# Token transposes moved ahead of the second modulation chunk in a fused trunk layer

## What was changed

The tokens and the identity matrix are loaded ahead of the first modulation chunk, and chunk 4 is loaded as soon as the last token transpose is done, ahead of the constants and of the second projection weight. TensorE transposes all eight token tiles behind the product of chunk 0 and ahead of that of chunk 2. ScalarE and VectorE evict them unmodulated, ScalarE the even ones and VectorE the odd ones; later the modulation is applied in place on `h1T` in SBUF, by VectorE for tiles 0 to 2 and ScalarE for tile 3 of each half. The product of chunk 4 moves from between the tails of the first two column pairs to before the job `zP1`. The two `spin` runs become 40 and 12 products long, from 22 and 44, and the PSUM slots of the first 17 jobs are assigned anew.

```diff
--- before.py
+++ after.py
@@ -96,8 +96,8 @@
 
 
 Z_PAIRS = ("xl", "c", "xs", "gl", "b", "uf")
-FRONT = [(n, 1) for n in ("ar0", "ar2", "ada_a0", "xt0", "xt1", "xt2", "xt3", "zP0", "ar1", "ar3", "zP4", "ada_a1",
-                          "xt4", "xt5", "xt6", "xt7", "zP1", "xlC", "xlD", "ar4", "cC", "cD", "l00r", "l00i", "ar5",
+FRONT = [(n, 1) for n in ("ar0", "xt0", "xt1", "xt2", "xt3", "xt4", "xt5", "xt6", "xt7", "ar2", "ada_a0", "zP0",
+                          "ar1", "ar3", "zP4", "ada_a1", "ar4", "zP1", "xlC", "xlD", "cC", "cD", "l00r", "l00i", "ar5",
                           "xsA", "xsB", "xsC", "xsD", "l01r", "l01i", "ar6", "glA", "glB", "glC", "glD", "ar7",
                           "bA", "bB", "l10r", "l10i", "bC", "bD", "ar8", "l11r", "l11i", "ufA", "ufB", "ar9",
                           "ufC", "ufD", "ar10", "fa0", "fa1", "fa2", "fa3", "fa4", "ada_b0", "fy0", "ar11", "fy1",
@@ -109,7 +109,8 @@
 JOB = {n: i for i, (n, _) in enumerate(FRONT)}
 
 
-EARLY = (0, 1, 2, 3, 0, 1, 2, 3, 0, 2, 1, 3, 0, 2, 1, 3)
+EARLY = (0, 1, 2, 3, 1, 2, 3, 1, 2, 0, 3, 1, 0, 3, 2, 1, 0)
+H1_VECTOR = (0, 1, 2)
 SLOT = [EARLY[i] if i < len(EARLY) else (i + 1) % 4 for i in range(len(FRONT))]
 
 
@@ -408,9 +409,9 @@
         s_asum = sem("modulation_summed")
         s_scond = sem("scond_ready")
         s_aact = sem("early_act")
-        s_sq1 = sem("x_squares")
+        s_sq1 = sem("x_squares_then_h1_by_scalar")
         s_rstd1 = sem("rstd1_ready")
-        s_xhat = sem("xhat_ready")
+        s_xhat = sem("xhat_then_h1_by_vector")
         s_mod1 = sem("mod1_ready")
         s_zm = sem("projection_inputs_mixed")
         s_xc = sem("xc_ready")
@@ -546,6 +547,14 @@
                 return copy(probT[p % 2][:, h % 2, t, :], psum[:, 2, 0:NT])
             return copy(probT_ctx[p % 2][:, h % 2, :], psum[:, 2, 0:NCTX])
 
+        def wait_h1(eng, half, k=None):
+
+            if k is None or k in H1_VECTOR:
+                done = len(H1_VECTOR) if k is None else H1_VECTOR.index(k) + 1
+                eng.wait_ge(s_xhat, TT + len(H1_VECTOR) * half + done)
+            if k is None or k not in H1_VECTOR:
+                eng.wait_ge(s_sq1, TT + half + 1)
+
         def wait_filled(eng, name):
             eng.wait_ge(filled, filled_count(name))
 
@@ -611,20 +620,20 @@
             sp.sem_inc(x_go, 1)
             load("cond", cond, a["cond"].rearrange("p (k n) -> p k n", n=2))
             load("cols", cols[:, :], a["cols"])
-            ring("ada0", a["w_ada"][0])
             load("x0", xtok[:, 0:3, :], x_dram[:, 0:3, :])
             load("x1", xtok[:, 3:TT, :], x_dram[:, 3:TT, :])
+            load("consts", consts[:, 0:P], a["consts"][:, 0:P])
+            ring("ada0", a["w_ada"][0])
             ring("ada2", a["w_ada"][2])
-            load("consts", consts[:, 0:P], a["consts"][:, 0:P])
             ring("win0", a["w_in"][0])
             ring("ada1", a["w_ada"][1])
             ring("ada3", a["w_ada"][3])
+            sp.wait_ge(filled, filled_count(f"xt{KD - 1}"))
+            ring("ada4", a["w_ada"][4])
             load("lruw", lruw, a["lruw"].rearrange("p (k n) -> p k n", k=8))
             sp.wait_ge(loaded["consts"], 16)
             load("consts", consts[:, P:NCONST], a["consts"][:, P:NCONST])
             ring("win1", a["w_in"][1])
-            sp.wait_ge(filled, filled_count(f"xt{KD - 1}"))
-            ring("ada4", a["w_ada"][4])
             ring("ada5", a["w_ada"][5])
             load("rows", rows[:, :], a["rows"])
             load("cache", ckvT[:, :, NT:KEYS], a["ckv_cache"].rearrange("p (k n) -> p k n", k=2))
@@ -837,16 +846,16 @@
                     mm(psum[:, slot, 896:896 + P], ones[:, :], ones[:, :], start=True, stop=True)
 
             pe.wait_ge(s_set, 1)
-            spin(22, 3)
+            spin(40, 3)
             pe.wait_ge(s_scond, 1)
             modulation(0)
-            spin(44, 3)
+            spin(12, 3)
+            pe.wait_ge(loaded["consts"], 16)
+            pe.wait_ge(s_xhat, TT)
+            for k in range(KD):
+                tokens_T(k)
             modulation(2)
-            pe.wait_ge(loaded["consts"], 16)
             modulation_T("ada_a0", (0, 2))
-            pe.wait_ge(s_xhat, TT)
-            for k in range(4):
-                tokens_T(k)
             lo_t, hi_t = slice(0, HT), slice(HT, NT)
             low, high = h1T[:, 0:HK, :], h1T[:, HK:KD, :]
 
@@ -865,7 +874,7 @@
                 x = {0: low[:, :, lo_t], 1: high[:, :, lo_t], 2: z_mix1, 3: z_diff, 5: z_mix2, 6: high[:, :, hi_t]}.get(n)
                 for k in range(HK):
                     if p < 2 and n in (0, 1):
-                        wait_drained(pe, f"xt{HK * n + k}")
+                        wait_h1(pe, n, k)
                     ins = mm(dst, w_n[:, k, :], z_mix0[:, k // 2, k % 2, :] if n == 4 else x[:, k, :],
                              start=(k == 0), stop=(k == HK - 1))
                 return ins
@@ -892,8 +901,7 @@
             modulation(3)
             z_product(1, 4, o[:, 512:512 + HT]).then_inc(filled, 1)
             modulation_T("ada_a1", (1, 3))
-            for k in range(4, KD):
-                tokens_T(k)
+            modulation(4)
 
             def lru_gates(d, j):
                 for x in range(2):
@@ -904,7 +912,6 @@
 
             z_job("zP1", (0, 1), (1, 1))
             z_tail(0)
-            modulation(4)
             z_tail(1)
             lru_gates(0, 0)
             modulation(5)
@@ -1447,12 +1454,15 @@
                     .then_inc(drain(f"ar{ch}"), 1)
 
             def modulate(k):
-                o = take(act, f"xt{k}")
-                A(h1T[:, k, 0:NLAT], o[:, 0:NLAT], ACT.Identity, bias=ada[:, k, 0:1], scale=mod1[:, k, 0:1])
-                A(h1T[:, k, NLAT:NT], o[:, NLAT:NT], ACT.Identity, bias=ada[:, k, 1:2],
-                  scale=mod1[:, k, 1:2]).then_inc(drain(f"xt{k}"), 1)
+                x = h1T[:, k, :]
+                wait_drained(act, f"xt{k}")
+                A(x[:, 0:NLAT], x[:, 0:NLAT], ACT.Identity, bias=ada[:, k, 0:1], scale=mod1[:, k, 0:1])
+                A(x[:, NLAT:NT], x[:, NLAT:NT], ACT.Identity, bias=ada[:, k, 1:2],
+                  scale=mod1[:, k, 1:2]).then_inc(s_sq1, 1)
 
             take_rows(0)
+            for k in range(0, KD, 2):
+                A(h1T[:, k, :], take(act, f"xt{k}")[:, 0:NT], ACT.Copy).then_inc(drain(f"xt{k}"), 1)
             take_rows(2)
             act.wait_ge(s_mod1, 1)
             def keep(name, *places):
@@ -1464,16 +1474,14 @@
                     ins = A(z_kept[p % 2][k], o[:, 512 * i:512 * i + HT], ACT.Copy)
                 ins.then_inc(drain(name), 1)
 
-            modulate(0)
-            modulate(2)
+            modulate(3)
             act.wait_ge(s_sq1, TT)
             keep("zP0", (0, 0), (1, 0))
             take_rows(1)
             take_rows(3)
             keep("zP4", (0, 1), (1, 1))
             act.wait_ge(s_mod1, 2)
-            modulate(4)
-            modulate(6)
+            modulate(7)
 
             def lru_act(n):
 
@@ -1788,11 +1796,15 @@
                 summed[0] += 1
                 dve.wait_ge(s_asum, summed[0])
 
+            for k in range(1, KD, 2):
+                v.tensor_copy(h1T[:, k, :], take(dve, f"xt{k}")[:, 0:NT]).then_inc(drain(f"xt{k}"), 1)
+
             def modulate(k):
-                o = take(dve, f"xt{k}")
-                v.tensor_scalar(h1T[:, k, 0:NLAT], o[:, 0:NLAT], mod1[:, k, 0:1], ada[:, k, 0:1], ALU.mult, ALU.add)
-                v.tensor_scalar(h1T[:, k, NLAT:NT], o[:, NLAT:NT], mod1[:, k, 1:2], ada[:, k, 1:2],
-                                ALU.mult, ALU.add).then_inc(drain(f"xt{k}"), 1)
+                x = h1T[:, k, :]
+                wait_drained(dve, f"xt{k}")
+                v.tensor_scalar(x[:, 0:NLAT], x[:, 0:NLAT], mod1[:, k, 0:1], ada[:, k, 0:1], ALU.mult, ALU.add)
+                v.tensor_scalar(x[:, NLAT:NT], x[:, NLAT:NT], mod1[:, k, 1:2], ada[:, k, 1:2],
+                                ALU.mult, ALU.add).then_inc(s_xhat, 1)
 
             early = ada[:, 0:16, :].rearrange("p (g m) c -> p g m c", g=2)
             early_b = spread(col("b_ada", 0, 16).rearrange("p (g m) -> p g m", g=2), 3, 2)
@@ -1802,12 +1814,12 @@
                                        in1=spread(col("g1", 4 * i, 4), 2, 2), op0=ALU.add,
                                        op1=ALU.mult).then_inc(s_mod1, 1)
                 dve.wait_ge(s_mod1, i + 1)
-                modulate(4 * i + 1)
-                modulate(4 * i + 3)
+                for k in H1_VECTOR:
+                    modulate(4 * i + k)
 
             lo_t, hi_t = slice(0, HT), slice(HT, NT)
             high4 = h1T[:, HK:KD, :].rearrange("p (a b) n -> p a b n", a=2)
-            wait_drained(dve, *[f"xt{k}" for k in range(HK, KD)])
+            wait_h1(dve, 1)
             dve.wait_ge(s_h1m, 1)
             wait_filled(dve, "ar1")
             v.tensor_tensor(z_mix1.rearrange("p (a b) n -> p a b n", a=2), high4[:, :, :, hi_t], z_mix0,
@@ -2486,7 +2498,7 @@
 
             z_mix(0, 0)
```

(2 more changed lines are left out.)

## What the kernel has to compute

```python
def rmsnorm(x, g):
    xf = x.astype(F32)
    y = xf * lax.rsqrt(jnp.mean(xf * xf, axis=-1, keepdims=True) + EPS)
    return (y * g.astype(F32)).astype(x.dtype)

def adaln(cond, w, b):
    m = jax.nn.silu(cond) @ w + b
    return jnp.split(m, 6, axis=-1)

def trunk_layer(x, mod, p, lru_h0, ctx_ckv, ctx_kr):
    sh1, sc1, g1, sh2, sc2, g2 = mod
    h = rmsnorm(x, p['norm1_g']) * (1 + sc1) + sh1
    mix, ctx_state = token_mixing(h, p, lru_h0, ctx_ckv, ctx_kr)   # first step: z = h @ p['w_in']
    x = x + g1 * mix
    h = rmsnorm(x, p['norm2_g']) * (1 + sc2) + sh2
    x = x + g2 * hier_moe(h, p)
    return x, ctx_state
```

## Where the time went without the edit

| | before |
|---|---|
| time, median of 3 runs (lowest to highest) | 1050.33 us (1050.26 to 1055.65) |
| time of the profiled execution | 1048.16 us |
| its span in the trace | 1046.3 us |
| TensorE matmul busy | 987.6 us, 94% of the span |
| VectorE busy | 515.8 us, 49% |
| ScalarE busy | 232.9 us, 22% |
| GpSimd busy | 264.7 us, 25% |
| chain that ended last, by engine | PE 80%, DMA 11%, DVE 3%, issue 2%, ACT 1% |

### One profiled run, no edit

One profiled execution on the slowest core, in us unless ns is written; L12 is line 12 of the kernel. 1 busy time (PEld: TensorE's weight loads), 2 busy tenths in 40 slices (PEclk: granted clock), 3 DMA queues, 4 the chain that ended last, 5 costly groups with the idle time before them and its releaser, 6 DMA issues.

```text
span 1046.3 us, 11771 instructions
## 1 busy us (share of the span) xinstructions
PE 987.6 (94%) x4340; PEld 588.9 (56%) x4340; DVE 515.8 (49%) x1018; ACT 232.9 (22%) x464; POOL 264.7 (25%) x268
## 2 busy tenths in 40 slices
PE   8999999999899999999999999999999998878785
PEld 7666566655555677777777777745574333322231
DVE  3478651246645345567667555537673322222223
ACT  3223430134545311111111111111111222111121
POOL 0333210112630223445365334200010211211201
PEclk9999999999999999999999999999999999998998
DMA  9844355000000371221312411274379999999995
GB/s 369 338 155 180 131 216 207 1 6 2 1 1 1 101 292 51 84 68 51 101 51 70 163 60 61 80 280 163 113 293 366 337 403 399 398 427 399 403 407 175
DMA packets 37770, 193.67 MB, mean 185 GB/s; under 512 B 7674, under 2 KB 12602, under 8 KB 27856
## 3 DMA queue, kind: packets, MB, share of 16 engines
q1 hardware_dynamic: 32944, 182.31, 45.3%
q0 software_dynamic: 4624, 10.06, 3.9%
q10 hardware_dynamic: 144, 0.52, 0.1%
HBM read 185.50 MB, written 14.09 MB: 191 GB/s over the span
## 4 chain that ended last, share of the span: by engine, by line
PE 80%; DMA 11%; DVE 3%; issue 2%; ACT 1%; SPq 1%; POOL 0%; POOLq 0%; DVEq 0%; ACTq 0%
PE psum L1113 23%; PE psum L1331 7%; PE psum L869 7%; PE psum L1147 7%; PE psum L1189 7%; DMA r_bv<-in_w_e 4%; PE psum L1347 4%; PE psum L963 3%; DMA r_w<-in_w_ada 3%; PE psum L1047 3%; DMA r_w<-in_w_e 2%; PE psum L1063 2%; PE psum L1074 2%; PE psum L992 2%; DMA r_w<-h_scratch,tab 2%
## 5 line engine op out<-in xcount | busy, mean ns | idle before, releaser
L1113 PE MATMUL psum<-r_h,r_w 128*128 128x320 f32 x512 | 143.6, 433 | 0.0
L2607 POOL TENSOR_TENSOR r_w<-r_w 128x512 f32<-128x512 f32 x64 | 84.6, 1330 | 221.8 <-PE psum L1113 155.6
L1113 PEld LDWEIGHTS psum<-r_h,r_w 128*128 128x128 f32 x512 | 97.1, 190 | 40.6 <-issue 0.3
L1113 PE MATMUL psum<-r_ys,r_w 128*128 128x320 f32 x384 | 111.2, 432 | 0.0
L1113 PEld LDWEIGHTS psum<-r_ys,r_w 128*128 128x128 f32 x384 | 73.0, 190 | 30.4
L1616 ACT ACTIVATE r_bv<-r_bv 128x320 f32<-128x320 f32 x64 | 30.1, 470 | 239.1 <-DVE r_bv L2144 239.1
L2635 POOL DMA_INDIRECT out_y<-r_bv,tab x17 | 26.8, 1576 | 201.8 <-DVE r_bv L2408 201.8
L1189 PE MATMUL psum<-r_w,r_bv 128*128 128x512 f32 x160 | 72.2, 597 | 0.0
L2153 DVE TENSOR_TENSOR r_t<-psum,r_t 128x320 f32<-128x320 f32 x112 | 52.3, 484 | 9.3 <-PE psum L1147 7.9
L2144 DVE TENSOR_TENSOR sqbuf<-psum,r_bv 128x320 f32<-128x320 f32 x32 | 15.7, 492 | 64.3 <-PE psum L1113 64.3
L2130 DVE SCALAR_TENSOR_TENSOR r_t<-r_bv,r_t 128x320 f32<-128x320 f32 x48 | 46.7, 974 | 1.2 <-ACT r_bv L1616 1.2
(11 more groups left out here) (461 smaller groups left out, 2009.3 us busy)
## 6 DMA issues: line engine op xcount, KB each, us to landing
r_a<-in_w_ada SPq DMA_DIRECT2D x8, 2048.0 KB, 8.7
r_w<-in_w_gate SPq DMA_DIRECT2D x32, 512.0 KB, 4.7
r_a<-in_w_e SPq DMA_DIRECT2D x6, 2048.0 KB, 31.4
r_c<-in_w_e SPq DMA_DIRECT2D x5, 2048.0 KB, 30.5
r_c<-in_w_e SPq DMA_DIRECT2D x8, 1024.0 KB, 34.8
r_w<-in_w_e SPq DMA_DIRECT2D x4, 2048.0 KB, 34.5
r_ys<-in_w_e SPq DMA_DIRECT2D x4, 2048.0 KB, 36.0
r_bv<-in_w_e SPq DMA_DIRECT2D x4, 2048.0 KB, 37.0
```

What stands on the lines that cost most here:

```text
L1113: ins = mm(gate_bank(u, n), w[:, k, :], x[:, k, :], start=(k == 0), stop=(k == HK - 1))
L2607: g.tensor_tensor(w_mix[n], x, y, op).then_inc(s_wm, 1)
```

## Timing with the edit

Run time stayed within half a per cent, up by 0.31%.

| | before | changed |
|---|---|---|
| time, median of 20 runs each (lowest to highest) | 1052.26 us (1048.87 to 1055.65) | 1055.47 us (1053.53 to 1057.86) |
| ratio, 95% interval | | 1.0031 (1.0021 to 1.004) |
| time and span of the profiled execution | 1048.16, 1046.3 us | 1054.4, 1052.6 us |
| first product of the projection begins | 28.06 us | 33.24 us |
| second half of the projection begins | 45.14 us | 49.14 us |

What follows compares the result with a forecast made beforehand. Modulation weight loading was taken to bound up to 37.04 us, then TensorE. About 1.0 us plus chunk 4's 1.85 us gave 2.8 us, minus 1.2 us from the first half: 1.6 us gained, 1048.5 us, range 1045.8 to 1051.5.

Steps and rivals of the forecast that it cites:

- the 1.6 us of the forecast: Net gain of the whole reordering: 2.8 us gained around the second half minus 1.2 us lost in the first.
- the start of the first projection product: First half of the projection: expected near 29.5 us instead of 28.06, behind chunk 0, all eight transposes and chunk 2.
- a delay of 1.2 us from the first half of the projection: Part of the later first projection product that carries through, as that product before ended just as chunk 1 landed.
- a gain of 2.8 us behind it: Second half starts about 1.0 us earlier, if chunk 4 follows chunk 3 within 5 us, plus chunk 4's 1.85 us.
- The new place of chunk 4: Before the projection's second half, chunk 4's product covers the modulation wait and no longer costs 1.85 us at 58.33 us.
- Chunk 3 still lands near 37 us: Sequential loading of modulation weights: bytes queued ahead of chunk 3 stay the same, so its landing stays near 37 us.
- The strongest opposite way: Before the second half: late chunk 4 or late transposes after the idle gap hold TensorE 3 to 4 us; about 1053 us.

## Afterwards

### Why the prediction was wrong

The forecast was a gain: 1048.5 us, range 1045.8 to 1051.5, against 1050.33 us then known for before. Measured were 1055.47 us against 1052.26 us, ratio 1.0031 (1.0021 to 1.004), a loss of 3.3 us.

The kernel became slower because the new order leaves TensorE idle in its first 33 us, behind which its clock falls to half for some us, and because it lets GpSimd work beside a VectorE convolution that TensorE then waits for. At a fixed later point, the product of modulation chunk 5, the changed kernel was 3.83 us late (74.91 against 71.08 us) where the forecast had it 1.6 us early. In the traces 2.2 us of the lateness go with the slower clock and 1.6 us are the wait for VectorE; the 1.6 us of the forecast were lost because the new order itself gains nothing. Another 1.5 us came in the attention stage; it too went away with GpSimd held back.

**Main cause, first part: the TensorE clock.** The prediction costed every TensorE piece of the front at its full-speed duration and put the start of the first projection product near 29.5 us. It began at 33.24 us (28.06 before) and ended at 38.0 us (32.5 before). Chunk 0 of the modulation now lands behind the tokens, at 16.0 us instead of 10.2, and TensorE stood idle 4.11 us for it. The granted clock fell to 0.50 (1.2 GHz) from 16 to 20 us, chunk 0's product took 3.64 us instead of 1.92, and the warm-up of 12 products of ones behind it 3.76 us instead of the 2.94 us it takes where the clock held; that is 1.72 + 0.82 = 2.5 us, and the transposes queue behind both. The prediction had put nothing for this in its sum; it named the idle gap only in its opposite case, and there as a late start of the transposes. It is not this one gap alone. With the first warm-up made longer (58 products instead of 40) to fill it, the clock fell later, the projection product took 5.95 us instead of 4.83, it ended at the same 38.0 us, and the kernel stayed at a ratio of 1.0036. In the changed front TensorE also waits for the row copy of chunk 2 and for the modulation just ahead of that product, so it is busy only 1.3 to 2.8 of the 4 us from 28 to 32 us in the runs where these gaps are open; in the kernel before it was busy 3.19 of the 4 us ahead of that product. Only with products of ones in all these gaps, and GpSimd held back as told below, did the clock stay at 1.00 up to that product's end. That run took a ratio of 0.9999 (0.9988 to 1.001), where with GpSimd held alone the ratio was 1.0013 (0.9998 to 1.0028). These intervals overlap, so the filling is not shown in the time. In the traces it is worth 1.23 us at chunk 5's product (71.08 against 72.31 us), and another 0.94 us lie between the changed kernel and the run with GpSimd held alone at the start of the second half (49.14 against 48.20 us), where the clock fell behind 32 us and not behind 16: together the 2.2 us. The Trainium skill, "TensorE: Matmul & The Clock Gate", section "What's actually happening", says that the slow clock is the default and activity lifts it, and that the point of change moves from run to run. These traces agree: the first warm-up of 40 products takes 10.57, 11.56 and 12.06 us in three of them, and the fall comes at 16 us or at 32 us in kernels with the same front.

**Main cause, second part: VectorE slowed by GpSimd.** The prediction took the 1.85 us of chunk 4's product out from between the last products (tails) of the first two column pairs and asked for nothing in return. Part of it came back as a 1.58 us wait of TensorE for VectorE just ahead of chunk 5's product. VectorE's convolution took 9.7 us instead of 6.9, single instructions of it 1.36 us instead of 0.34 and 1.44 instead of 0.56, where GpSimd's weight mixes (1.3 to 1.8 us each) ran beside it. Before, GpSimd had been idle there for 11.16 us, waiting for a small load. With the product of chunk 4 moved ahead, its buffer came free earlier, the small load was issued at 49.64 us instead of 60.61, and that wait was gone. With GpSimd made to wait until TensorE reached the point where it had resumed before, the convolution took 6.9 us again, TensorE's wait vanished, and the ratio fell from 1.0031 to 1.0013 (0.9998 to 1.0028). Between two kernels that both have the first warm-up of 58 products, holding GpSimd took the ratio from 1.0036 (1.0023 to 1.0049) to 0.9999 (0.9983 to 1.0014), intervals that are clearly apart. The Trainium skill, "SBUF — State Buffer", section "Who interferes with whom", says that VectorE and GpSimd share one pair of ports as an exclusive lock. The trace fits this, though it does not show the ports: beside mixes of 1.31 and 1.79 us the two instructions took 1.02 and 0.88 us longer, which is less than one mix, and the mix itself took up to 1.79 us instead of 1.28.

**What the order itself costs: the forecast's sum, mis-sized.** With GpSimd held and all gaps filled, so that both causes are away, chunk 5's product begins at 71.08 us, as before. So the reordering as such gains nothing, where the forecast had 1.6 us. Its two terms were a delay of 1.2 us from the first half of the projection and a gain of 2.8 us behind it. In that run the first projection product began at 31.05 us, 3.0 us later than before and 1.5 us later than forecast: chunk 0's product could begin only at 16.45 us (0.35 us of this is a later landing than in the run with GpSimd held alone), and all eight transposes, chunk 2's product, its copy and its transposes follow one after another. It ended at 35.8 us, 3.3 us late, and chunk 3's product began 2.9 us late, at 40.0 us instead of 37.1; the forecast had let only 1.2 us through. This first term is the one that was mis-sized: 2.9 us at full clock instead of 1.2. The later part then gave back 2.9 us, close to the 2.8 us forecast: the second half began 1.8 us late instead of 2.9, and 1.85 us more came from chunk 4.

**What held.** The new place of chunk 4 is worth at least its length of 1.85 us: with it moved back between the tails (and GpSimd held), chunk 5's product began 2.3 us later and the time rose to a ratio of 1.0051 (1.0033 to 1.0069). Chunk 3 still lands near 37 us, as forecast (issued at 19.80 us, landed 16.9 us later), but it ceased to be the limit, as its product began only at 42.20 us. And delay at chunk 5 does reach the expert stage: from there to 764 us the distance keeps its length within 0.2 us in six of eight profiles.

**The strongest opposite way**, named as transposes that start late after the idle gap behind the longer warm-up, or a late chunk 4, with about 1053 us, had the right place and nearly the right size (2.7 us over its 1050.33 us, against 3.2 us measured). Chunk 4 was in time (landed 13.8 us after 27.89 us, used at 47.28). The size was in part luck: what was missing is that idle time can also slow the work behind it, and the wait for VectorE.

**What stays open.** From chunk 5's product to the first VectorE instruction of the chain behind the gated branches the distance is 693.2 to 693.4 us before and in all five runs with GpSimd held, and 694.8 and 695.0 us in the two changed kernels without, in which the clock fell once more in the attention stage. The changed kernel and then the kernel before, from 276 to 282 us:

```profile
276.00:282.00 6.00, 5.16 (x20) 3.44 (x19) 3.82 (x6) 4.10 (x7) 0.92 (x1) 0.72 0.00 0
```
```profile
276.00:282.00 6.00, 5.89 (x31) 3.85 (x29) 4.77 (x6) 3.49 (x9) 5.84 (x3) 1.00 0.00 1
```

Both times, with 40 and with 58 products in the first warm-up, holding GpSimd alone took this 1.5 us away (694.8 to 693.2 us, 695.0 to 693.4 us), so it belongs to the shifted GpSimd work; by which path, and whether the fall of the clock makes up the 1.5 us, was not looked into. At the expert stage the profiled execution is then 5.35 us behind (769.70 against 764.35 us), while the medians differ by 3.2 us; that last stage differs by up to 4.4 us between profiles, and where the rest went was not settled. The run with the gaps filled changed three fillers at once, so it does not share out their effect, and filling the gaps without holding GpSimd was not tried. Nor do these runs settle when the clock falls behind an idle stretch: it stayed at 1.00 in the kernel before behind a stretch of 4 us with 2.13 us busy, and with chunk 4 moved back behind one with 2.08 us busy, while with GpSimd held alone it fell behind one with 2.20 us.

### What to carry to other kernels

Before moving a load behind others, look at what TensorE does until it lands and in the waits after it: idle time there can be paid a second time by a slower clock in the work that follows, so cost the next matmuls at both levels, and when filling gaps fill all of them, since with one filled the fall only moved to the next. Filling is worth trying, not a sure gain: here it gave 1.2 us in the trace and nothing clear in the time. When a small load comes earlier, ask which engine had been parked on it and what it will now run beside; VectorE's SBUF work can be slowed by GpSimd's and then hold up TensorE, which waits for VectorE; here this was the part that showed in the time. Judge a front-end reordering by the start of a fixed later instruction in the traces, as the last stage here varies by more than the whole effect.

### What was unexpected of the hardware

The clock fell also behind several short idle stretches with work between them, none of them longer than 2.6 us, and not always: in the run with GpSimd held TensorE was busy 2.20 of the 4 us before 32 us, and the granted clock was 0.65 over the next 4 us, in which it was busy throughout; with 3.90 of 4 us filled it stayed 1.00, but it also stayed 1.00 behind 2.08 of 4 us in the run with chunk 4 moved back. A VectorE instruction of 0.34 us became 1.36 us beside a GpSimd instruction, and one of 0.17 us became 1.17 us in another run. And with a first warm-up of 58 products, chunk 0's product began at 17.3 to 17.6 us, against 16.1 to 16.5 us with 40 or 48: the load of chunk 0, issued at the same time, took 14.20 us instead of 12.75 in the run with the longer warm-up alone, with no cause found in the trace.
